# Another place for a feed-forward block's last weights, and a new order around a projection and attention

## What was changed

The last down part of each feed-forward block takes slots 0 to 3 in place of 8 to 11, and its splitting waits for the end of the last up part, no longer for the end of the down part before. The first projection group of layer 1, 256 columns wide, is packed two slices to a slot into slots 4 to 7. At the last down part of layer 0 a square is made 8 pieces after its gained activation, and the sums follow. The token statistics of tiles 3 to 5 and 6 to 8 are made after units 2 and 5, ahead of the next unit. The wait for the reading of the last unit moves from before attention's first transposes to before its first logits; ScalarE's last two store issues move behind the first copies.

```diff
+        def slot_of(g, k):
+            return (4 + k // 2, 256 * (k % 2)) if g == ODD0 else (8 * half_of[g] + k, 0)
...
             if g == ODD0 + 1:
-                eng.wait_ge(dn_mm, 24 * FGROUPS)
+                eng.wait_ge(dn_mm, 24 * (FGROUPS - 1))
...
# pe_project
-                    sl = 8 * half_of[g0 + g] + k
+                    sl, sc = slot_of(g0 + g, k)
...
# pe_attention
             def logits(n):
                 j, i = plan.steps[n]
                 job = plan.jobs[j]
+                if n == 0:
+                    pe.wait_ge(unit_read, UBASE[layer] + len(UNITS[layer]))
...
-            pe.wait_ge(unit_read, UBASE[layer] + len(UNITS[layer]))
...
# pe_ffn, down
-                        sl = 8 + 2 * f + m // 4
+                        sl = (0 if last else 8) + 2 * f + m // 4
...
# act_project, at its end
-            act_store(act, layer, len(UNITS[layer]) - 2)
-            act_store(act, layer, len(UNITS[layer]) - 1)
...
# act_attention
             for use in plan.early[-1]:
                 bank7(use)
+            act_store(act, layer, len(UNITS[layer]) - 2)
+            act_store(act, layer, len(UNITS[layer]) - 1)
...
# act_ffn
-            act.wait_ge(dn_mm, db + 24 * (FGROUPS - 1))
-            ffn_hi(act, up_slice(layer, FGROUPS), 8, 4)
+            act.wait_ge(upf_mm, ub + 6 * FGROUPS)
+            ffn_hi(act, up_slice(layer, FGROUPS), 0, 4)
             if layer == 0:
                 group_slices(split_hi, act, ODD0, range(KT))
-                for v in range(24):
-                    act.wait_ge(dn_add, 24 * (FGROUPS - 1) + v + 1)
-                    act_gained_hi(act, 2, v)
-                    norm_square(act, 2, v)
+                for v in range(24 + KT):
+                    if v < 24:
+                        act.wait_ge(dn_add, 24 * (FGROUPS - 1) + v + 1)
+                        act_gained_hi(act, 2, v)
+                    if v >= KT:
+                        norm_square(act, 2, v - KT)
...
# pool_project
-                if g == 0 and t % 3 == 0:
-                    token_rstd(t // 3)
+                if u == 0:
+                    token_rstd(0)
                 rstd(u)
+                if u in (2, 5):
+                    token_rstd((u + 1) // 3)
...
# pool_ffn
-            ffn_lo(pool, up_slice(layer, FGROUPS), 8, 4)
+            ffn_lo(pool, up_slice(layer, FGROUPS), 0, 4)
...
# dve_project
-                if u < TILES and u % 3 == 0:
-                    dve_token_mean(dve, layer, u // 3)
+                if u in (0, 2, 5):
+                    dve_token_mean(dve, layer, (u + 1) // 3)
                 sums(u)
...
# dve_ffn
-                for v in range(24):
-                    add(v, db + 24 * (FGROUPS - 1), True)
-                    if v:
-                        dve_norm_acc(dve, 2, *divmod(v - 1, KT))
-                    if v % 2 == 0 and v:
+                for v in range(24 + KT):
+                    if v < 24:
+                        add(v, db + 24 * (FGROUPS - 1), True)
+                    if v % 2 == 0 and 0 < v <= 24:
                         gained_lo(dve, 2, v - 1)
+                    if v > KT:
+                        dve_norm_acc(dve, 2, *divmod(v - KT - 1, KT))
                 dve_norm_acc(dve, 2, 2, KT - 1)
-                gained_lo(dve, 2, 23)
```

More of the change, by code:

```diff
@@ L570, in load_slice, with split_hi, split_lo @@
             eng.dma_start(raw[:, i % 4, 0:width], src).then_inc(raw_in[i % 4], 16)
-        def split_hi(eng, i, sl, width):
+        def split_hi(eng, i, at, width):
+            sl, c = at
             eng.wait_ge(raw_in[i % 4], 16 * (i // 4 + 1))
-            eng.activation(ring_hi[:, sl, 0:width], raw[:, i % 4, 0:width], ACT.Copy).then_inc(hi_done, 1)
-        def split_lo(eng, i, sl, width):
+            eng.activation(ring_hi[:, sl, c:c + width], raw[:, i % 4, 0:width], ACT.Copy).then_inc(hi_done, 1)
+        def split_lo(eng, i, at, width):
+            sl, c = at
             eng.wait_ge(hi_done, i + 1)
-            eng.tensor_tensor(ring_lo[:, sl, 0:width], raw[:, i % 4, 0:width],
-                              ring_hi[:, sl, 0:width].bitcast(F32), ALU.subtract).then_inc(lo_done, 1)
+            eng.tensor_tensor(ring_lo[:, sl, c:c + width], raw[:, i % 4, 0:width],
+                              ring_hi[:, sl, c:c + width].bitcast(F32), ALU.subtract).then_inc(lo_done, 1)
         def group_slices(fn, eng, g, ks):
@@ L591, in group_slices @@
                         group_free(eng, g)
-                    fn(eng, i, 8 * half_of[g] + k, width)
+                    fn(eng, i, slot_of(g, k), width)
         def proj_units(groups_of):
@@ L899, in pe_project @@
                         pe.wait_ge(lo_done, first_slice[g0 + g] + k + 1)
-                    sl = 8 * half_of[g0 + g] + k
-                    pe.matmul(out, act_hi[:, k, c0:c1], ring_hi[:, sl, 0:width], start=(k == 0), stop=False)
-                    pe.matmul(out, act_lo[:, k, c0:c1], ring_hi[:, sl, 0:width], start=False, stop=False)
-                    mm = pe.matmul(out, act_hi[:, k, c0:c1], ring_lo[:, sl, 0:width], start=False,
+                    sl, sc = slot_of(g0 + g, k)
+                    pe.matmul(out, act_hi[:, k, c0:c1], ring_hi[:, sl, sc:sc + width], start=(k == 0), stop=False)
+                    pe.matmul(out, act_lo[:, k, c0:c1], ring_hi[:, sl, sc:sc + width], start=False, stop=False)
+                    mm = pe.matmul(out, act_hi[:, k, c0:c1], ring_lo[:, sl, sc:sc + width], start=False,
                                    stop=(k == KT - 1))
```

## The program it belongs to

```python
for layer in range(DEPTH):                      # DEPTH = 2, D_MODEL = 1024, D_FF = 2816
    xp = rmsnorm(hp, norm_mix[layer])           # and the same for the sample frames hs
    if layer % 2 == 0:
        aq, ak, av, iq, ik, iw, bq, bk, bv = even_project(xp, pos_p, *ew)
        ...                                     # top-k attention (A) beside chunk-band attention (B)
        mix_p = jnp.concatenate([out_a, out_b], axis=-1) @ w_out_even[li]
    else:
        q, k, v = odd_project(xp, pos_p, w_in_odd[li], c_q_norm[li], c_k_norm[li])
        mix_p = band_prompt(q, k, v, C_LEFT_CHUNKS, None, c_sinks[li]) @ w_out_odd[li]
    hp = hp + mix_p
    hp = hp + swiglu(rmsnorm(hp, norm_ffn[layer]), w_ffn_in[layer], w_ffn_out[layer])

def rmsnorm(x, g):
    y = x32 * lax.rsqrt(jnp.mean(x32 * x32, axis=-1, keepdims=True) + EPS)
    return (y * g.astype(jnp.float32)).astype(x.dtype)

def swiglu(x, w_in, w_out):
    gate, up = jnp.split(x @ w_in, 2, axis=-1)
    return (jax.nn.silu(gate) * up) @ w_out
```

## Where the time went without the edit

| | |
|---|---|
| time, median of 3 runs | 2906.07 us (lowest 2902.66) |
| the profiled execution: its own time, its span | 2898.18 us, 2896.4 us |
| mean granted clock of TensorE | 0.976 |
| TensorE matmuls busy | 2706.3 us, 93% |
| VectorE / ScalarE / GpSimd busy | 46% / 32% / 29% |
| DMA | 154.76 MB, mean 53 GB/s |
| TensorE busy, 1600 to 1700 us | 91.84 us, clock 0.95 |
| TensorE busy, 1700 to 1760 us | 51.56 us, clock 0.91 |
| TensorE busy, 1800 to 1850 us | 41.34 us, clock 0.95 |

### One profiled run, no edit

One profiled execution on the slowest core, in us unless ns is written; L12 is line 12 of the kernel. 1 busy time (PEld: TensorE's weight loads), 2 busy tenths in 40 slices (PEclk: granted clock), 3 DMA queues, 4 the chain that ended last, 5 costly groups with the idle time before them and its releaser, 6 DMA issues. The chain is left out here.

```text
span 2896.4 us, 41850 instructions
## 1 busy us (share of the span) xinstructions
PE 2706.3 (93%) x16695; PEld 2459.3 (85%) x16695; DVE 1318.7 (46%) x2840; ACT 930.7 (32%) x2105; POOL 829.5 (29%) x886
## 2 busy tenths in 40 slices
PE   4999996788899999999999989899999999999998
PEld 3766684566699999999999978677999999999998
DVE  6439998988424222222222255695422222222223
ACT  3355505566623211111111151496221111111110
POOL 7577721000024222222222067312232222222220
PEclk8999998899999999999999999999999999999999
DMA  4211132011111111111111012211011111111111
GB/s 135 75 37 55 61 129 95 28 39 34 63 59 58 46 44 44 44 44 44 44 44 44 17 60 89 86 38 45 23 51 44 44 44 44 44 44 44 44 44 62
DMA packets 90962, 154.76 MB, mean 53 GB/s; under 512 B 12240, under 2 KB 27472, under 8 KB 90640
## 3 DMA queue, kind: packets, MB, share of 16 engines
q1 hardware_dynamic: 72832, 128.74, 14.3%
q10 hardware_dynamic: 17936, 23.35, 2.3%
HBM read 127.13 MB, written 24.92 MB: 52 GB/s over the span
## 5 line engine op out<-in xcount | busy, mean ns | idle before, releaser
L820 PE MATMUL s_banks<-act_hi,ring_hi 128*128 128x352 f32 (+1 forms) x2496 | 818.5, 328 | 5.2 <-DVE act_lo L1902 4.5
L822 PE MATMUL s_banks<-act_hi,ring_lo 128*128 128x352 f32 (+1 forms) x2496 | 814.9, 326 | 0.0
L821 PE MATMUL s_banks<-act_lo,ring_hi 128*128 128x352 f32 (+1 forms) x2496 | 814.3, 326 | 0.0
L1557 POOL TENSOR_TENSOR ring_lo<-raw,ring_hi 128x512 fp32r<-128x512 f32 x264 | 336.4, 1302 | 1195.8 <-ACT ring_hi L1385 1194.2
L820 PEld LDWEIGHTS s_banks<-act_hi,ring_hi 128*128 128x128 f32 x2496 | 469.5, 188 | 7.3 <-DVE act_lo L1902 5.0
L821 PEld LDWEIGHTS s_banks<-act_lo,ring_hi 128*128 128x128 f32 x2496 | 470.7, 189 | 1.0 <-issue 0.3
L822 PEld LDWEIGHTS s_banks<-act_hi,ring_lo 128*128 128x128 f32 x2496 | 469.1, 188 | 0.0
L1953 DVE TENSOR_TENSOR silu_out<-silu_out,s_banks 128x384 f32<-128x384 f32 x132 | 70.3, 532 | 829.7 <-ACT silu_out L1398 829.7
L1964 DVE TENSOR_TENSOR xT<-xT,bank 128x352 f32<-128x352 f32 (+1 forms) x480 | 253.4, 532 | 191.7 <-PE bank L822 191.7
L1398 ACT ACTIVATE silu_out<-s_banks 128x384 f32<-128x384 f32 x132 | 62.6, 475 | 783.9 <-PE s_banks L822 783.9
L820 PE MATMUL bank<-hT_hi,ring_hi 128*128 128x352 f32 (+1 forms) x960 | 313.6, 327 | 0.0
(11 more groups left out here) (162 smaller groups left out, 3831.0 us busy)
## 6 DMA issues: line engine op xcount, KB each, us to landing
raw<-in_w_up SPq DMA_DIRECT2D x176, 256.0 KB, 3.1
raw<-in_w_down SPq DMA_DIRECT2D x88, 256.0 KB, 3.0
raw<-in_w_even SPq DMA_DIRECT2D x40, 256.0 KB, 2.7
raw<-in_w_out SPq DMA_DIRECT2D x32, 256.0 KB, 2.9
scratch_cq<-p_out ACTq DMA_DIRECT2D x18, 256.0 KB, 2.0
q_tok<-scratch_cq SPq DMA_DIRECT2D x9, 512.0 KB, 3.3
xT<-in_xT SPq DMA_DIRECT2D x8, 544.0 KB, 5.2
out_yT<-xT SPq DMA_DIRECT2D x8, 544.0 KB, 2.7
```

The lines of the kernel that those rows point to most:

```text
L820: pe.matmul(out, w_hi, x_hi, start=first, stop=False)
L821: pe.matmul(out, w_hi, x_lo, start=False, stop=False)
L822: return pe.matmul(out, w_lo, x_hi, start=False, stop=last)
L1557: pool.tensor_tensor(ring_lo[:, sl + k, :], raw[:, k % 4, :], ring_hi[:, sl + k, :].bitcast(F32), ALU.subtract).then_inc(lo_done, 1)
```

## Expected

TensorE is busy 93% of the span, so only its gaps and half-speed stretches can be won. The terms together give 30 us of 2906, so 2876 us, range 2863 to 2892.

## On the chip

New time over old: 0.9914, so faster.

The changed kernel takes 2876.44 us against 2902.29 us for the kernel before (medians of 6 runs each): a ratio of 0.9914, 95% interval [0.9902, 0.9927]. One run of the kernel before took 4459.30 us and is left out of the ratio. The profiled execution took 2872.28 us, its span is 2870.5 us, 25.9 us shorter than before; the work is the same.

A forecast was written before the change was run, and what follows sets the result against it.

The forecast's parts named there:

- Layer 0's last down group: Last down-projection group of layer 0: from about 39.5 us to about 28 us, 11 to 12 us less.
- a lock step of addition, square and accumulation: In layer 0's last down-projection group: the lagging squares break it and take 8 of 24 squares off the group.
- The projection behind it: Projection after layer 0's last down-projection: of 8.3 us waiting for reads of its PSUM banks, 4 to 5 us come back.
- two of three stops: In that projection: waits for PSUM bank reads, mostly for the next three tiles' token statistics; two of three such stops go.
- The start of layer 1's attention: With transposes and copies under the last unit's chain, first logits come some 6.5 us after that unit, not 13 us.
- Layer 1's last down group: Last down-projection group of layer 1: half of the 7.4 us wait for split weights, plus a slow stretch: 5 us.
- Layer 0's start of attention: The start of attention in layer 0: gives perhaps 2 us.
- the squares left behind: Slower case, 2912 us: 8 squares after the last piece, about 4 us, delay first unit's statistics; TensorE drops to half speed.

## Review

### Why the prediction was right, and where its steps were not

The prediction gave 2876 us, 30 us less than the 2906 us it started from; measured were 2876.4 us against 2902.3, 26 us less. That the time itself was met so closely is luck: the gain was put 4 us too high, and the time that it was taken from was about as much too high. The main cause is the one it put first: with the last down group's weights in free slots and the next projection's weights packed beside them, ScalarE and GpSimd split both while TensorE still works on the down group before. With that part of the change alone the kernel took 14.7 us less than the kernel before (2889.61 against 2904.31 us, ratio 0.9944 [0.9922, 0.9965]); its trace shows 9.0 us less at layer 0's last down group and 5.9 us at layer 1's. The terms of the sum, one by one:

- **Layer 0's last down group, 11 to 12 us less: near in size (39.5 to 26.8 us, 12.8 less), wrong in one of its reasons.** With the slots and the early splitting alone it fell to 30.5 us, and TensorE's granted clock there rose from 0.87 to 1.00; the other 3.8 us are the lag of the squares. The prediction said that making the squares 8 pieces later would also break a lock step of addition, square and accumulation. The traces show none: two pieces take 2.95 us after the change and 2.94 us before it, each time with VectorE idle for 0.17 us. So VectorE takes 1.47 us per piece, not the 1.15 us that the prediction reckoned with. The size came out near all the same, in part by luck: the last piece's matmuls end 4.2 us before VectorE begins to add that piece, a lead that the sum did not count. With the squares made at once again the down group took 29.9 us from its first matmul instead of 26.1, and the projection's first group 37.7 instead of 41.4. The whole kernel took 2877.61 us, 1.2 us more than the changed one, which is within the intervals. So the lag only moves work of VectorE past the last addition.
- **The projection behind it, 4 to 5 us less: this step failed; its first group took 41.4 us from its first matmul, 41.1 before.** Making the statistics of tiles 3 to 8 ahead of their units is worth 3.5 us (37.7 us in the kernel with every part of the change but the lag, 41.1 us with the slots alone). Only 1.7 us of this is shorter waiting for PSUM banks (8.4 to 6.7 us between these two kernels), where the prediction let two of three stops go; the rest goes with a granted clock of 0.95 in place of 0.88. What the sum took too small is the delay by the squares left over. Two thirds of 8.3 us of stops are 5.5 us, so a gain of 4 to 5 us leaves about 1 us for it. But the first statistics came 8.0 us after the last addition began, 2.8 us in the kernel without the lag, and that made the first group 3.7 us longer (41.4 against 37.7 us), which uses up the gain of the statistics.
- **The start of layer 1's attention, 6.5 us less: 3.5 us.** The prediction took the first logits as the milestone; they did come 7.8 us sooner after the last unit's matmuls (5.3 us for 13.0). But the first mask on VectorE came only 3.5 us sooner. ScalarE's split of output-projection weights moved up together with the transposes, since the last two stores, which wait for VectorE, no longer stand ahead of it. It woke GpSimd, whose half of the split ran beside the last unit's rotary operations and stretched VectorE's last stretch from 2.8 to 6.1 us. With GpSimd held back until VectorE was done, the stretch was 2.8 us again and the first mask 3.2 us sooner. Yet the kernel took 2878.11 us, no less than with the change: in its trace the splits run beside the first masks, and the granted clock over the 35 us from the last unit's matmuls on is 0.71, where the changed kernel has 0.85.
- **Layer 1's last down group, 5 us less: 5.9 us,** the same in all five kernels that have the new slots. The stop and the slow stretch behind it are gone (the mean granted clock of the group is 0.89 before and 1.00 after).
- **Layer 0's start of attention, 2 us:** layer 0 up to its last down group came out 3.2 us shorter. Kernels with the same code there came out from 3.2 us shorter to 0.9 us longer than the one profile of before, so this term can't be settled from these traces. The same holds for the 1.7 us in layer 1 between the first mask and the last down group.

The prediction's account of how the kernel could get slower, by the squares left behind, was sized at 2912 us. Its mechanism is real: the first group is 3.7 us longer with the lag and its granted clock 0.92, where it is 0.95 without. But that costs only the 3.8 us that the lag had won in the down group. The Trainium skill, in SBUF — State Buffer, section Who interferes with whom, says that a VectorE instruction with two SBUF inputs contends with a GpSimd instruction that reads SBUF, and one with at most one SBUF input, outside VectorE's two-port performance modes, does not. The traces agree: beside GpSimd's splits the rotary products of two SBUF tiles took 1.49 us where they take 0.42 alone, while the masks, which read PSUM and one SBUF tile, took 0.96 us beside them and 0.95 alone.

What stays open: why TensorE's clock stayed low longer in the kernel with GpSimd held, and whether it does so in most of its runs. The trace shows TensorE busy for 1.56 of 5 us ahead of the fall, but no run changed that alone.

### What to carry to other kernels

Look for weight preparation that waits for a buffer and stands in the same queue as the work that releases the next stage; another free buffer is worth both the stop itself and the place in the queue. Before deferring work to relieve a loop, see whether the loop waits or is full: if an engine has 0.17 us idle in 2.95, deferring only moves the time, and what waits behind that engine's program order pays. When transposes or copies are moved up, ask what else moves up behind them and which engine it will run beside.

### What the runs showed of the hardware that was not expected

What VectorE's operations lost beside GpSimd's weight splits hardly depended on their own size: 128x4 operations of 0.16 us took 0.99 and 1.19 us, 128x256 ones of 0.42 us took 1.49 us, and a 128x512 one of 0.69 us took 1.63 us. Most lost 0.8 to 1.1 us, somewhat less than the length of one split (1.2 to 1.4 us); the first 128x512 one in the row lost only 0.16 us. And at attention's start earlier work did not mean an earlier end: in the kernel with GpSimd held a first mask 3.2 us sooner was followed by 10 us of TensorE at 1.2 GHz, in the one trace that there is.
